# VectorE makes the first column halves, and weight, measure and store work is reordered around it

**Trace summary.** How to read it: one execution, slowest core, us unless ns; L and a number is a source line. 1 busy time by engine, 2 the same in 40 slices (tenths; PEclk the granted TensorE clock), 3 DMA queues, 4 the chain that set the end, 5 groups by cost and what they waited for, 6 DMA issues and landing times.

```text
span 409.7 us, 5517 instructions; the slowest of 8 cores (405.6 to 409.7 us)
## 1 busy us (share of the span) xinstructions
PE 397.5 (97%) x2075; PEld 338.7 (83%) x2075; DVE 280.4 (68%) x466; ACT 197.1 (48%) x298; POOL 57.8 (14%) x93
## 2 busy tenths in 40 slices
PE   7999999999999999999999999999999999999994
PEld 7989988888887888888888888888888878798783
DVE  1866999999979879636423163258548999989342
ACT  3756978718465363256044251122124786865120
POOL 0002204362013000300021020100000121323000
PEclk9999999999999999999999999999999999999999
DMA  7999764835786576100384411120120531665011
GB/s 182 311 342 329 259 222 160 269 124 174 223 304 237 205 260 229 52 2 0 92 297 176 129 53 51 53 61 16 53 77 26 187 97 49 234 188 204 22 53 52
DMA packets 23987, 61.98 MB, mean 151 GB/s; under 512 B 3084, under 2 KB 8472, under 8 KB 23832
## 3 DMA queue, kind: packets, MB, share of 16 engines
q1 hardware_dynamic: 22808, 60.32, 44.3%
q10 hardware_dynamic: 1152, 1.30, 1.4%
HBM read 55.31 MB, written 4.20 MB: 145 GB/s over the span
## 4 chain that ended last, share of the span: by engine, by line
PE 65%; DVE 15%; ACT 7%; DMA 6%; issue 4%; SPq 1%; POOL 0%; DVEq 0%; POOLq 0%; ACTq 0%
PE banks L1721 42%; PE banks L1833 16%; DMA b_raw<-w_early 4%; PE banks L1803 3%; ACT scores L1000 3%; PE banks L1940 2%; DVE w_lo L1156 2%; DVE kv_lo L1190 2%; PE banks L1960 2%; DMA w_raw<-w_early 2%; DVE conv_out L1237 2%; SPq L531 1%; DVE late_lo L1156 1%; DVE scores L1333 1%; ACT probs_t L1010 1%
## 5 line engine op out<-in xcount | busy, mean ns | idle before, releaser
L1721 PE MATMUL banks<-kv_hi,x_parts 128*128 128x512 f32 x320 | 98.7, 389 | 0.0
L1721 PEld LDWEIGHTS banks<-kv_hi,x_parts 128*128 128x128 f32 x320 | 59.9, 188 | 12.3
L1721 PE MATMUL banks<-kv_lo,x_parts 128*128 128x512 f32 x160 | 62.3, 389 | 0.0
L1833 PE MATMUL banks<-x_parts,kv_hi 128*128 128x512 f32 x192 | 59.5, 391 | 0.0
L1156 DVE TENSOR_TENSOR w_lo<-w_raw,w_hi 128x1024 fp32r<-128x1024 f32 x36 | 43.2, 1218 | 9.2 <-ACT w_hi L767 6.9
L1237 DVE SCALAR_TENSOR_TENSOR conv_out<-conv_in,small_all,conv_out 128x256 f32<-128x256 f32 x120 | 49.0, 476 | 0.0
L767 ACT CAST w_hi<-w_raw 128x1024 fp32r<-128x1024 f32 x32 | 33.0, 1046 | 19.1 <-DMA w_raw<-w_early 19.0
L1833 PEld LDWEIGHTS banks<-x_parts,kv_hi 128*128 128x128 f32 x192 | 35.7, 188 | 7.5
L1833 PE MATMUL banks<-x_parts,kv_lo 128*128 128x512 f32 x96 | 37.4, 389 | 0.0
L1721 PEld LDWEIGHTS banks<-kv_lo,x_parts 128*128 128x128 f32 x160 | 30.0, 188 | 6.3
L1000 ACT ACTIVATE scores<-scores,neg_max 128x1024 f32<-128x1024 f32 (+1 forms) x16 | 25.2, 1577 | 16.6 <-DVE neg_max L1342 16.6
(11 more groups left out here) (181 smaller groups left out, 759.8 us busy)
## 6 DMA issues: line engine op xcount, KB each, us to landing
w_raw<-w_early SPq DMA_DIRECT2D x32, 512.0 KB, 6.3
x_raw<-x_cols SPq DMA_DIRECT2D x16, 512.0 KB, 4.1
late_raw<-w_late SPq DMA_DIRECT2D x12, 512.0 KB, 4.2
kv_raw<-w_early SPq DMA_DIRECT2D x8, 512.0 KB, 13.7
rows_early<-x_rows SPq DMA_DIRECT2D x8, 512.0 KB, 5.9
rows_late<-x_rows SPq DMA_DIRECT2D x8, 512.0 KB, 5.1
w_raw<-w_early SPq DMA_DIRECT2D x8, 256.0 KB, 9.3
b_raw<-w_early SPq DMA_DIRECT2D x4, 512.0 KB, 16.3
```

Of the source, the lines that this page charges most:

```text
L1721: done = nc.tensor.matmul(out, a, w, start=first and part == 0, stop=last and part == 2)
L1833: done = nc.tensor.matmul(out.rearrange("p (a b n) -> p a b n", a=2, b=2), w[:, k, cols], x, start=k == 0 and part == 0, stop=k == KD - 1 ...
```

**Starting point.**

| | before |
|---|---|
| time, median of 3 runs | 410.09 us (409.82 to 410.41) |
| the profiled execution | 411.52 us, span of its slowest core 409.7 us |
| spans of the 8 cores | 405.6 to 409.7 us |
| granted TensorE clock of the cores | 0.997 to 0.999 |
| TensorE matmuls (PE) busy | 397.5 us, 97% |
| TensorE weight loads (PEld) busy | 338.7 us, 83% |
| VectorE (DVE) busy | 280.4 us, 68% |
| ScalarE (ACT) busy | 197.1 us, 48% |
| chain that ended last | PE 65%, DVE 15%, ACT 7%, DMA 6%, issue 4% |

**Reference program.**

```python
h = rmsnorm(x, norm_pre_g)
u_c, z_c, q, k, v, z_a, g = split_cols(h @ w_in)             # 1024 x 5632 weights
y_c = (silu(layernorm(conv31(a * sigmoid(b)))) * silu(z_c)) @ w_conv_proj     # a, b = halves of u_c
lam = exp(sum(q1 * k1)) - exp(sum(q2 * k2)) + lambda_init
y_a = (rmsnorm(softmax(q0 k0) v - lam * softmax(q1 k1) v) * silu(z_a)) @ w_attn_proj
out = (sigmoid(g0) * y_c + sigmoid(g1) * y_a) @ w_out
x + rmsnorm(out, norm_post_g)
```

**Change tried.** It does five things: VectorE makes the high parts of the first two column tiles (own_hi), with a semaphore of its own; the second input's first three column groups go through chunks 0 and 1 together, and the third follows the first two by a chunk from chunk 2 on, so that the broadcast of rstd stands behind one more chunk of it; the query weights' chunks 2 and 3 and the key halves of tile 0 are split ahead of the lambda chain on ScalarE and VectorE; the measures of token rows 5, 6 and 7 and the loads of rows 7 stand earlier, and chunks of the stream are issued between other loads; the stores of gates 0 and 1 are issued behind two chunks of the group that followed them, and before the other two.

```diff
--- before.py
+++ after.py
@@ -419,7 +419,7 @@
     lam_loaded = sem("lam_loaded")
     const_loaded, const_set, masks_step = sem("const_loaded"), sem("const_set"), sem("masks_step")
     own_loaded = [sem(f"own_loaded{k}") for k in range(KD)]
-    own_hi_ready, own_lo_ready = sem("own_hi_ready"), sem("own_lo_ready")
+    first_hi_ready, own_hi_ready, own_lo_ready = sem("first_hi_ready"), sem("own_hi_ready"), sem("own_lo_ready")
     squared_ready, summed_step = sem("squared_ready"), sem("summed_step")
     half_loaded, half_hi_ready = [sem(f"half_loaded{j}") for j in range(CHUNKS)], sem("half_hi_ready")
     w_loaded = [sem(f"w_loaded{u}") for u in range(RING)]
@@ -510,6 +510,13 @@
     def spread_turn(s):
         return 16 * 4 * MAPS * (s // 2 + 1)
 
+    def wait_own_high(engine, k):
+
+        if k < 2:
+            engine.wait_ge(first_hi_ready, k + 1)
+        else:
+            engine.wait_ge(own_hi_ready, k - 1)
+
     def own_cols(i):
         return slice(i * SEG + PAD, (i + 1) * SEG)
 
@@ -613,22 +620,28 @@
         load_x(1)
         load_rows(1)
         load_stream(QUERY)
+        load_stream(Z_ATTN, (0,))
         load_rows(2)
         load_x(2)
+        load_stream(Z_ATTN, (1,))
         load_rows(3)
-        load_stream(Z_ATTN)
+        load_stream(Z_ATTN, (2, 3))
         load_rows(4)
         load_stream(GATE0, (0,))
         load_rows(5)
         load_x(3)
-        load_stream(GATE0, (1, 2, 3))
-        load_stream(GATE1)
+        load_stream(GATE0, (1,))
         load_rows(6)
+        load_stream(GATE0, (2, 3))
+        load_stream(GATE1, (0,))
+        load_rows(7)
+        load_stream(GATE1, (1, 2, 3))
+        load_stream(GATE2, (0, 1))
         spill_gates(0)
-        load_stream(GATE2)
-        load_rows(7)
+        load_stream(GATE2, (2, 3))
+        load_stream(GATE3, (0, 1))
         spill_gates(1)
-        load_stream(GATE3)
+        load_stream(GATE3, (2, 3))
         load_stream(CONV_OUT, (0,))
         spill_gates(2)
         load_stream(CONV_OUT, (1,))
@@ -748,6 +761,8 @@
 
         def square_own(j):
 
+            for k in (2 * j, 2 * j + 1):
+                act.wait_ge(own_loaded[k], 16)
             if j >= 2:
                 act.wait_ge(summed_step, 2 * (j - 2) + 1)
             nc.scalar.activation(squared[j % 2][:, :, :], own_raw[:, 2 * j:2 * j + 2, :], ACT.Square)\
@@ -864,7 +879,8 @@
             act.dma_start(own_raw[:, k, :], dram["own_cols"][:, k, :]).then_inc(own_loaded[k], 16)
         for j in range(CHUNKS):
             for half in range(2):
-                split_own(2 * j + half)
+                if j >= 1:
+                    split_own(2 * j + half)
                 split_half(j, half)
             if j < 2:
                 square_own(j)
@@ -899,15 +915,15 @@
         nc.scalar.activation(z_conv[:, :, :], z_conv[:, :, :], ACT.Silu).then_inc(z_silu, 1)
         scale_keys(0)
         split_w(QUERY, (0, 1))
+        split_keys(0)
+        split_w(QUERY, (2, 3))
         act.wait_ge(lam_step, 2)
         for j in range(2):
             nc.scalar.activation(lam[:, 2 + j:3 + j], lam[:, j:j + 1], ACT.Exp).then_inc(lam_exp, 1)
-        split_keys(0)
         split_x(1)
         measure(2)
 
         act.wait_ge(own_rstd_ready, 2)
-        split_w(QUERY, (2, 3))
         split_x(2)
         measure(3)
         split_w(Z_ATTN, (0, 1))
@@ -921,25 +937,26 @@
         scale_keys(1)
         split_w(GATE0, (0,))
         split_keys(1)
+        measure(5)
 
         split_w(GATE0, (1,))
         split_x(3)
-        measure(5)
         split_w(GATE0, (2,))
         for i in range(OWN):
             project_out(("za", i), i, attn_gate[:, i, :], ACT.Silu)
 
+        measure(6)
         split_w(GATE0, (3,))
         split_w(GATE1, (0, 1))
         gates_out(0)
 
-        split_w(GATE1, (2, 3))
-        measure(6)
+        split_w(GATE1, (2,))
+        measure(7)
+        split_w(GATE1, (3,))
         split_w(GATE2, (0, 1))
         gates_out(1)
 
         split_w(GATE2, (2, 3))
-        measure(7)
         split_w(GATE3, (0, 1))
         gates_out(2)
 
@@ -1163,7 +1180,11 @@
                 subtract_high(w_lo[slot][:, :], w_raw[slot][:, :], w_hi[slot][:, :], w_lo_ready)
 
         def split_own(k):
-            dve.wait_ge(own_hi_ready, k + 1)
+            if k < 2:
+                dve.wait_ge(own_loaded[k], 16)
+                nc.vector.tensor_scalar(own_hi[:, k, :], own_raw[:, k, :], norm_g[:, k:k + 1], None, ALU.mult)\
+                    .then_inc(first_hi_ready, 1)
+            wait_own_high(dve, k)
             nc.vector.scalar_tensor_tensor(out=own_lo[:, k, :], in0=own_raw[:, k, :], scalar=norm_g[:, k:k + 1],
                                            in1=own_hi[:, k, :].bitcast(F32), op0=ALU.mult, op1=ALU.subtract)\
                 .then_inc(own_lo_ready, 1)
@@ -1738,7 +1759,7 @@
             first, second = 2 * j, 2 * j + 1
             for k, part in ((first, 0), (first, 1), (second, 0), (second, 1), (first, 2), (second, 2)):
                 if part == 0:
-                    pe.wait_ge(own_hi_ready, k + 1)
+                    wait_own_high(pe, k)
                     pe.wait_ge((half_hi_ready, w_hi_ready)[k % 2], j + 1)
                 elif part == 1:
                     pe.wait_ge(own_lo_ready, k + 1)
@@ -1790,11 +1811,11 @@
         for j in range(CHUNKS):
             if j == CHUNKS - 1:
                 sum_squares()
-            for c in range(2):
+            for c in range(CT - 1 if j < CHUNKS - 2 else 2):
                 second_input(c, outs[c], (2 * j, 2 * j + 1))
-        second_input(2, outs[2], range(KD // 2))
+        second_input(2, outs[2], range(KD - 4, KD - 2))
         spread_rstd()
-        second_input(2, outs[2], range(KD // 2, KD))
+        second_input(2, outs[2], range(KD - 2, KD))
         second_input(3, claim(("b", 3))[:, 0:OWN_T], range(KD))
 
         def turn(job, sources, width=P):
```

**Effect.** The kernel needs nearly the same time, 0.22% less.

| | before | after |
|---|---|---|
| time, median of 21 runs each | 410.29 us (409.67 to 410.96) | 409.30 us (408.67 to 410.89) |
| ratio after to before | | 0.9978, 95% interval 0.9970 to 0.9986 |
| the profiled execution | 411.52 us, span 409.7 us | 410.88 us, span 409.1 us |
| spans of the 8 cores | 405.6 to 409.7 us | 404.9 to 409.1 us |
| VectorE, ScalarE busy | 280.4, 197.1 us | 281.0, 195.6 us |

The change gains 1.0 us; 2.3 were forecast, and 409.3 lies inside the range but at under half of the forecast gain. Some launches of every kernel run several per cent longer, with one die at a lower clock; the ratios here leave them out, and the medians given with the experiments count them.

What follows compares the result with a forecast made beforehand. TensorE, busy 97% of the span, was taken to bound the kernel. Gains of 0.4 + 0.7 + 0.95 + 0.5 = 2.55 us, less 0.25 for new waits, took 410.09 us to 407.8 us, range 406.5 to 409.5.

Steps and rivals of the forecast that it cites:

- Query: Before the query weights' third chunk: TensorE's stall behind lambda, key halves and an x tile goes, 0.95 us gained.
- Gates: At 125 to 129 us: TensorE's idle 0.47 us, from weight chunks held behind the gates' store, goes; 0.5 us gained.
- small new waits: Allowance of 0.25 us off the gain, as TensorE arrives over 2 us earlier at weight chunks and VectorE follows only in part.
- VectorE's full queue: Rival: TensorE waits at every gate chunk for VectorE's low parts among taps; early gain lost, 410.6 us; chance of slower 0.05.
- Second input: At 24 to 30 us: three column groups a chunk give VectorE time for b_lo; rstd's later broadcast costs 0.2; net 0.7 us.
- Start: TensorE's first real product, waiting 1.3 us for a ScalarE cast, comes about 0.4 us sooner with VectorE doing first halves.

**Why the prediction missed: a late core's stalls, and a stall traded for another.**

The change gains 1.0 us (410.29 to 409.30 us); 2.3 were forecast. The main cause of the measured outcome is the query part: with its weights split ahead of the lambda chain TensorE goes through z of the convolution and query in 34.3 instead of 35.3 us on every core, and the stage of attention z and gates gives back 0.6 us of that (55.6 instead of 55.0 us), because VectorE, which makes the low halves of the weights, cannot follow. The score stage gives 0.3 us, by accident, and the second input costs 0.1: 1.0 - 0.6 + 0.3 - 0.1 is 0.6 us. That is the gain of a core without other stalls, whose way from the first low weight product to the last product took 390.0 to 390.1 us before (four cores) and 389.4 to 389.6 after (six cores). The other 0.4 us of the measured 1.0 is not in these terms. Stalls that only late cores have are fewer after the change, and the time is that of the slowest core, so they are the likely source; no run priced them in time.

Point by point:

- **Query, 0.95 us forecast.** The stall before the third chunk, behind lambda, key halves and an x tile on VectorE, was rightly found and sized: 1.0 us is gained in its stage.
- **Gates, 0.5 us of gain and 0.25 us of small new waits forecast; this step failed, in size and in sign.** On the median core the stage became 0.6 us longer. TensorE arrives 1.0 us earlier, and at about 100 us VectorE is 0.8 us later (101.09 against 100.29 us), since its key halves now stand ahead of lambda and behind the turned keys: with the query part alone VectorE idles 1.17 us there and starts the next taps at 68.00 instead of 67.15 us. At about 102 us TensorE then waits 0.37 us for a low half that stands behind eight tap operations; by these figures VectorE had an estimated 1.4 us in hand there before (1.0 + 0.8 - 0.37), and it was used up. With one tap moved behind that chunk this stall was gone and one of 0.24 us came at the next chunk that stands behind taps, so the slack is used up at both. The forecast named VectorE's full queue as its strongest rival, and priced it too low in the sum. The gain of 0.5 us was to come of weight chunks that had been held behind the stores of the gates. Before, three of eight cores had such a stall (0.4 to 0.7 us at 127 to 129 us); on these VectorE had idled 2.2 to 2.5 us between 112 and 119 us for casts of chunks that landed late, on the others 0.8 to 1.7 us without a stall. After, one core has it, of 0.28 us. But with the old order of loads, stores and measures put back no core had it either, so the moved stores can't be shown to gain anything.
- **Second input, 0.7 us forecast; this step failed too.** 15.1 us before and 15.2 after on the median core. The slowest core of the profiled execution took 16.4 us (one other 16.1, six 15.1), and the sum took its stalls for everybody's. Nor does the term follow from its own figures: 0.52 us of idle less a wait of 0.2 is 0.3, and the other 0.4 was put down to weight loads without a number. With the new order alone the second input is 15.2 us on all 8 cores, so it does take the stalls of late cores away; but the broadcast of the norms (rstd) comes 10.5 instead of 9.6 us after the second input's start, VectorE is 0.9 us late with it, and the query's stall grows from 0.96 to 1.67 us: ratio 1.0000. The forecast saw the later rstd only as a wait of TensorE's for 0.2 us (at most 0.1 is there), not as a delay of all that VectorE does after it. In the whole change that delay costs little, as VectorE would wait for the keys in any case: it then waits 0.29 us for them instead of 1.17, and the taps begin at the same time, 68.06 against 68.00 us.
- **Start, 0.4 us forecast, by halving the first columns on VectorE.** On cores whose columns land late this is about right: TensorE's first product comes 0.59 us after the landing (7.58 to 8.17 us) instead of 1.21 (7.91 to 9.12), and the first low weight product 3.2 to 3.4 instead of 3.6 us after it. The earliest cores gain little (the first low weight product at 9.0 to 9.2 us after, 9.3 before): TensorE is busy until 6.7 to 8.2 us with the idle products that the kernel starts with. As a time it was not resolved: alone the part measured 0.9995 (0.9977 to 1.0013).
- **Not forecast: 0.3 us in the score stage.** Its median over the cores fell from 55.4 to 55.1 us in every kernel with two more VectorE instructions at the start, and also where these were two memsets of an unused tile. An issue gap of 0.27 us in VectorE's chain, on every core of the kernels without the two, vanished with the place of its instructions. As a time it was not resolved: the two memsets alone measured 0.9996 (0.9984 to 1.0008).

Behind much of this is an error of reading. The sum was made from the slowest core of a profiled execution of 411.52 us, 1.4 us above the median of the runs, and taken off a median of 410.09 us. On that core the way from the first low weight product to the last product was 392.2 us, and after the change six of eight cores need 389.4 to 389.6 us (the others 390.0 and 392.4): 2.6 us less, about the forecast sum of 2.55, but from other terms (second input 1.2, query 1.0, scores 0.3, gates 0.2). On the median core it went from 390.4 to 389.5 us. The launches say the same of the usual core: the median core's span was 407.2 to 407.3 us over 60 launches of the kernel before and 406.2 over 21 of the changed one.

As times the parts are too small to be added up: query alone 1.0006 (0.9989 to 1.0023), second input's order alone 1.0000 (0.9988 to 1.0013), start alone 0.9995 (0.9977 to 1.0013), query with queue (the order of loads, stores and measures) 0.9991 (0.9975 to 1.0007), everything 0.9978 (0.9970 to 0.9986). In the traces two of them make up the whole on the median core: query with queue 0.6 us (390.4 to 389.8) and start 0.3 us (to 390.1), against 0.9 for everything (to 389.5). The query part needs the queue part: alone it moves a measure of token rows 3.4 us back on ScalarE (61.7 to 65.1 us on cores that ran alike); SyncE waits for that measure before it issues the next rows and the weights behind them, and five of eight cores then wait 0.2 to 1.9 us for key rows. With the queue part these waits are gone on all cores. Yet with the queue part alone taken out of the whole change, the kernel measured 0.9967 (0.9953 to 0.9980), with such a wait of 0.5 us on one core and signs of one on another; why most cores are spared there, by the start, by the second input's order or by chance, was not tried and stays open. The Trainium skill ("Perfetto Trace Analysis", section "Tensor Engine Instruction (MATMUL, LD_WEIGHTS)") calls VectorE and ScalarE strict FIFOs. The traces agree: with the query part alone VectorE idled 1.17 us at the key halves with the lambda chain waiting behind.

Two things can't be settled here. The time of a launch is that of its slowest core, and after the change this was at best a core of 406.8 us and at worst one of 409.1, with four small w_lo stalls in the gates and one of 1.0 us by issue on TensorE; no run was made on what makes a core late. And whether moving one tap behind the stalled chunk gains anything is open (0.9961 against 0.9978, overlapping intervals).

**What to carry to other kernels.**

A stall counted on the slowest core of one execution is a gain only if the cores that decide the usual execution have it too: compare that execution's time with the median, and look for each stall on all other cores before summing. When a stall is taken from the engine that bounds, ask by how much the engine that feeds it runs ahead at every later hand-over, and whether the reorder has left that feeder waiting where small work used to fill the gap. Work moved back on one engine may be the signal that another's load queue waits for: follow its semaphore before moving it.

**What the runs showed of the hardware.**

- Two more VectorE instructions at the start of the program took away an issue gap of 0.27 us between two neighbouring instructions 320 us later, and 0.3 us of the score stage with it, whether they did work or not: the gap is on all 32 cores of the four profiled kernels without them and on none of the 48 of the six with them. The Trainium skill ("Runtime: NRT & Kernel Launch", section "Instruction fetch mechanics") says that an engine's instructions are fetched in blocks of 256; a gap that moves with an instruction's place fits that, though no run here shows where a block ends. The same section holds that fetching is hidden by the pace of issue; if this gap is one of fetching, it was not.
- TensorE showed a gap labelled issue in the score stage of 10 of the 80 profiled cores, each time before the same product, of 1.0 us on the slowest core after the change and 1.8 us on the slowest with the query part alone. What makes it was not tried.
- The cores of one launch start apart: the first low weight product came between 9.3 and 11.5 us before and between 9.0 and 10.8 us after. In the launch before, the four cores that began at 10.9 us or later had the four longest spans.
